# A mixture-of-experts stage whose first expert is fixed at compile time, with its weight loads, first splits and gather moved ahead of the router's ranking

## The chip, the core and the metric

The kernel runs on one core of one Trainium2 chip. The metric is the device time of one execution in microseconds (us). Lower is better. A measurement of this kernel is the median of a few executions.

## What is computed

The reference runs two layers over 256 tokens of width 1024 in float32. Each layer mixes four branches, merges them by gates, adds `merged @ w_out` to x, and then adds a feed-forward network. In layer 0 that is a dense SwiGLU; in layer 1 each token goes to its two best of eight experts:

```
t = h.reshape(B * S, D)
logits = (t @ router).astype(jnp.float32)
top_v, top_i = lax.top_k(logits, TOP_K)
top_w = jax.nn.softmax(top_v, axis=-1)
gates = jnp.sum(jax.nn.one_hot(top_i, N_EXPERTS) * top_w[..., None], axis=1)
for e in range(N_EXPERTS):
    out = out + gates[:, e:e + 1] * ((jax.nn.silu(t @ w1[e]) * (t @ w3[e])) @ w2[e])
```

An expert's w1 and w3 are 1024 x 3584 and its w2 is 3584 x 1024, so the eight experts bring 352 MB of weights, which are read once.

## The kernel before

Precision comes from splitting: ScalarE copies a float32 weight tile into a rounded part (`w_hi`), VectorE subtracts to get the rest (`w_lo`), and TensorE multiplies hi by hi, hi by lo and lo by hi.

**Work of the expert stage.** SyncE brings the weights as 336 loads of 1 MB into ten slots (`RAW`), eight in the arena and two in the ring. `ex.loads` lists them: for each of the 56 steps (7 steps of 512 hidden columns for each of 8 experts) two loads of w1 ("h1"), two of w3 ("h3"), and two of w2 of the step before. Each load makes two halves of 128x1024. ScalarE splits a half into one of six places (`AHEAD`), `split_half_hi`, line 616; VectorE makes its low part, `split_half_lo`, line 622; TensorE uses it (lines 1101, 1102, 1105 for experts at even positions). A place is split again only after TensorE has used it. SyncE loads into a slot again once the low parts of both its halves are made (line 705).

**Positions.** The eight experts are worked in an order that depends on the router. Positions 1, 3, 5 and 7 (`SMALL`) take the four experts with the fewest tokens: with at most 64 tokens, both parts of the tokens fit into one 128-wide tile and two matmuls do in place of three (lines 1054, 1057). Positions 0, 2, 4 and 6 take up to 128 tokens. If the fourth lightest expert has over 64 tokens or any has over 128, all engines branch to another path, `all_tokens`, instead of `gathered_experts`.

**What sets the order around the change.** Each engine works its instructions in the order written. In layer 1:

- SyncE issues the last `w_out` load, then the gain row of the second norm (line 688), waits for the whole new x (line 689), stores x to the output (line 691), waits for the experts' order (line 696), reads it, and only then issues the first expert load (line 709).
- VectorE adds the `w_out` product to x (line 1658), normalises (line 1622), makes the low part of h (line 1643), copies the logits (line 1968) and finds each token's two best experts (to line 1987).
- TensorE sums the choices into counts per expert ("most", lines 1040 and 1041) and into each token's place within its expert ("places", lines 1043 to 1045), with matmuls on old data between them that keep it busy (`keep_busy`, line 944).
- VectorE ranks the counts (`cnt`, lines 2008 to 2014), forms `most_i` (line 2015), which every engine reads to choose its path, copies the places (line 2017), makes the one-hot matrix from rank to position (line 2043) and the order `perm_i` (line 2049), moves the place of each token that didn't choose an expert out of range (`others`, lines 2051 to 2056), permutes the places to positions (`arrange`, lines 2039 and 2041), and makes the selection matrix of position 0 (`choose(0)`, line 1996).
- TensorE gathers the tokens of position 0 with that matrix: 32 matmuls into banks 5 and 7 (`gather`, line 1133). ScalarE and VectorE split the gathered tokens (`gathered_hi`, line 1492, and `gathered_lo`, line 2079), with the first halves of weights between: the first two after bank 5, the next four after bank 7. Then VectorE works out the tokens' gates (`weights`, lines 2022 to 2031, and a second `arrange`). TensorE waits for the split tokens (`hg_ready`) and starts the first step, "h1" of step 0.
- Within a step, TensorE transposes the hidden values (`turn_hidden`, line 1152). At the end of each expert, GpSimd adds its rows to the output in memory (line 766), which waits once for the store of x.

`const` is a table of constants loaded at the start; `want` in it says which rank stands at which position.

Of the kernel before, what the change touches and what calls it, by code (L numbers as in the profile page):

```python
# [46 lines left out]
SMALL = (1, 3, 5, 7)  # L47
FEW = 64
# [24 lines left out]
C_N = C_TOK + TT  # L73
# [4 lines left out]
def shape_constants():  # L78

    c = np.zeros((P, C_N), np.float32)  # L80
    c[:, C_ID:C_ID + P] = np.eye(P, dtype=np.float32)
    c[:, C_TRI:C_TRI + P] = np.triu(np.ones((P, P), np.float32), 1)
    pos = np.arange(T, dtype=np.float32)
    inv = (1.0 / (np.float32(10000.0) ** (np.arange(0, QK, 2, dtype=np.float32) / np.float32(QK)))).astype(np.float32)
    ang = (pos[:, None] * inv[None, :]).astype(np.float32)
    for t in range(TT):
        c[:, C_COS + 16 * t:C_COS + 16 * t + 16] = np.cos(ang[P * t:P * t + P])
        c[:, C_SIN + 16 * t:C_SIN + 16 * t + 16] = np.sin(ang[P * t:P * t + P])
    for g, w in enumerate((2, 4, 8, 16)):
        row = 1.0 / np.minimum(np.arange(T) + 1, w).astype(np.float32)  # L90
        c[64 * (g % 2):64 * (g % 2) + 64, C_INV + T * (g // 2):C_INV + T * (g // 2) + T] = row
    c[:, C_IOTA:C_IOTA + P] = np.arange(P)
    for t in range(TT):
        c[:, C_TOK + t] = np.arange(P * t, P * t + P)
    by_count = list(SMALL) + [p for p in range(E) if p not in SMALL]
    for r, p in enumerate(by_count):
        c[:, C_WANT + p] = r
    return c
# [111 lines left out]
def trunk_kernel(nc, x, norm1_g, w_in, w_gate, b_gate, w_branch, w_out, pool_w, pool_scale,  # L210
# [7 lines left out]
    with ExitStack() as ctx:  # L218
# [143 lines left out]
        token = const[:, C_TOK:C_TOK + TT]  # L362
        ones = sb("ones", [P, P])
# [297 lines left out]
        def _(sp):  # L661
# [27 lines left out]
            sp.wait_ge(x_part, 4 * (2 * L - 1))  # L689
            for t in range(TT):  # L690
                sp.dma_start(out[0, P * t:P * t + P, :], x_tok[:, t, :]).then_inc(x_stored, 16)
            values = {}
# [5 lines left out]
            for n, key in enumerate(ex.loads):  # L698
                j = n % RAW
                if n >= RAW:  # L700
                    for m in (2 * (n - RAW), 2 * (n - RAW) + 1):
                        if m in ex.whole:
                            sp.wait_ge(half_used, m + 1)
                        else:
                            wait_half_lo(sp, m)
                elif j >= MORE:

                    wait_freed(max(u for u in range(units) if u % SLOTS == j - MORE))
                sp.dma_start(raw_of(n), expert_drams(key, expert)).then_inc(raw_loaded[j], 16)
# [62 lines left out]
        def _(pe):  # L772
# [459 lines left out]

            pe.wait_ge(most_ready, 1)
# [3 lines left out]
            for c in range(2):  # L1237
                gather(0, c, 5 + 2 * c)
# [7 lines left out]
        def _(act_e):  # L1246
# [159 lines left out]
            for l in range(L):  # L1406
# [65 lines left out]
                if l == 0:  # L1472
                    ffn("dense", S_DENSE)
            act_e.wait_ge(diff_ready, 1)
# [29 lines left out]
            def gathered_experts():  # L1504
                gathered_hi(0, 0, 5)
                for m in range(2):
                    split_half_hi(m, m, None)
                gathered_hi(0, 1, 7)
                for m in range(2, AHEAD):
                    split_half_hi(m, m, None)  # L1510
# [50 lines left out]
            def all_tokens():  # L1561
                for m in range(AHEAD):
                    split_half_hi(m, m, None)
# [25 lines left out]
        def _(dve):  # L1589
# [376 lines left out]
            now = slice(1, E + 1)  # L1966
            wait_ready(dve, "logits")
# [21 lines left out]
            def choose(e):  # L1989

                for t in range(TT):
                    if e in SMALL:
                        last = ts(pick[:, t, :].rearrange("p (a n) -> p a n", a=2),
                                  iota[:, 0:FEW].unsqueeze(1).to_broadcast([P, 2, FEW]), place_p[:, t, e + 1:e + 2], None, ALU.is_equal)
                    else:
                        last = ts(pick[:, t, :], iota, place_p[:, t, e + 1:e + 2], None, ALU.is_equal)
# [9 lines left out]
            wait_ready(dve, "most")  # L2006
            counts = bank_of("most")
            step(stt(out=cnt, in0=iota[:, 0:E], scalar=1.0 / 16, in1=counts[:, 0:E], op0=ALU.mult, op1=ALU.add))
# [7 lines left out]
            wait_ready(dve, "places")  # L2016
            step(dve.tensor_copy(place[:, :, now], bank_of("places")[:, 0:TT * E].rearrange("p (t e) -> p t e", t=TT)))
# [16 lines left out]
            def arrange(n, src, dst):  # L2034

                if n > 0:
# [13 lines left out]
            others = chosen_p[:, :, now]  # L2050
            step(stt(out=others, in0=place[:, :, now], scalar=-2.0, in1=token.unsqueeze(2).to_broadcast([P, TT, E]),
                     op0=ALU.mult, op1=ALU.add))
            step(tt(others, others, counts[:, 0:E].unsqueeze(1).to_broadcast([P, TT, E]), ALU.add))
            step(ts(chosen[:, :, now], chosen[:, :, now], -1.0, 1.0, ALU.mult, ALU.add))
            step(tt(others, others, chosen[:, :, now], ALU.mult))
            step(tt(place[:, :, now], place[:, :, now], others, ALU.add))
            arrange(0, place, place_p)
            dve.wait_ge(sent, 2)
            choose(0)
# [43 lines left out]
            def gathered_experts():  # L2103
                gathered_lo(0, 0, 5)
                for m in range(2):
                    split_half_lo(dve, m, m)
                gathered_lo(0, 1, 7)
                for m in range(2, AHEAD):
                    split_half_lo(dve, m, m)
# [32 lines left out]
            def all_tokens():  # L2142
                for m in range(AHEAD):
                    split_half_lo(dve, m, m)
# [90 lines left out]
```

## Time and profile before

| | |
|---|---|
| time, median of 3 runs | 1530.13 us (1528.12 to 1530.63) |
| profiled execution, span from first to last instruction | 1526.3 us |
| its own time | not given apart from the span; the median lies 3.8 us above the span |
| busy, share of the span | TensorE 97%, VectorE 83%, ScalarE 72%, GpSimd 3% |
| mean granted TensorE clock | 0.994 |
| read from memory | 457.89 MB |
| the chain that ended last | PE 69%, DVE 21%, ACT 6% |

The profile is one execution on the chip. PE is TensorE's matmuls and PEld its weight loads, DVE is VectorE, ACT ScalarE, POOL GpSimd, and SP SyncE. A name with q (DVEq) is an engine's queue: register loads, branches and DMA issues stand there. A line number such as L622 is the line of the kernel. "x4" behind a group is the count of instructions in it; a bracket holds the idle time ahead of it and what ended that. Three stretches matter: the mixing and dense part up to about 594 us, the second norm and router from there to 634 us, and the experts from 634 us to the end.

### The profile page before, as it was taken

Reading aid. Unit: us, or ns where it says so; the run is one execution under the profiler, and the core shown is the slowest. Engines: PE = TensorE matmul, PEld = TensorE weight load, DVE = VectorE, ACT = ScalarE, POOL = GpSimd, SP = SyncE. Lnnn points to the kernel's source line nnn. Section 1 sums busy time; section 2 is a strip of 40 time slices with the busy share of each in tenths; the row PEclk is TensorE's granted clock in tenths of the full one; section 3 lists DMA queues with packets and bytes.
Section 4 is the critical chain, followed back from the end, with each engine's and each line's share of the span. In section 5 each row is a group of like instructions: output and inputs, shape, how many; then the busy total and the mean of one; then the engine's idle time right before and its main releaser. Section 6 shows DMA issues by size and latency. Waiting matters only on the chain.

```text
span 1526.3 us, 22553 instructions
## 1 busy us (share of the span) xinstructions
PE 1483.9 (97%) x8545; PEld 1266.8 (83%) x8545; DVE 1265.9 (83%) x1412; ACT 1099.5 (72%) x1315; POOL 42.0 (3%) x42
## 2 busy tenths in 40 slices
PE   8999999999999999899999999999999999999996
PEld 7999979999899997688777788777888777888774
DVE  5887775555587867798899998899998999989996
ACT  5685463333558663587799977899977899878995
POOL 4000000000000000000000000010000000000000
PEclk9999999999999999899999999999999999999999
DMA  9544445455354441599999999999999999999994
GB/s 279 195 163 169 139 182 198 178 188 194 136 196 153 180 166 69 239 421 421 409 406 421 421 415 417 361 406 421 416 420 412 349 422 421 414 422 384 376 421 152
DMA packets 65480, 463.63 MB, mean 304 GB/s; under 512 B 7530, under 2 KB 7766, under 8 KB 10070
## 3 DMA queue, kind: packets, MB, share of 16 engines
q1 hardware_dynamic: 63590, 457.22, 75.2%
q0 software_dynamic: 1728, 4.88, 1.9%
q8 instruction: 70, 1.15, 0.3%
q14 instruction: 44, 0.36, 0.1%
q10 hardware_dynamic: 48, 0.02, 0.0%
HBM read 457.89 MB, written 4.19 MB: 303 GB/s over the span
## 4 chain that ended last, share of the span: by engine, by line
PE 69%; DVE 21%; ACT 6%; issue 2%; DMA 1%; POOL 0%; SPq 0%; DVEq 0%; ACTq 0%
DVE w_lo L622 14%; PE bank L1101 10%; PE bank L1102 10%; PE bank L1105 10%; PE bank L796 9%; PE bank L797 9%; PE bank L798 9%; PE bank L1054 3%; PE bank L1057 3%; ACT w_hi L550 1%; ACT w_hi L616 1%; DMA ring<-in_w_in 1%; PE bank L1133 1%; DVE w_lo L558 1%; PE bank L849 1%
## 5 line engine op out<-in xcount | busy, mean ns | idle before, releaser
L622 DVE TENSOR_TENSOR w_lo<-arena,w_hi 128x1024 fp32r<-128x1024 f32 x527 | 617.3, 1216 | 38.6 <-ACT w_hi L616 33.4
L616 ACT ACTIVATE w_hi<-arena 128x1024 fp32r<-128x1024 f32 x527 | 531.5, 1054 | 69.7 <-PE bank L1105 63.5
L558 DVE TENSOR_TENSOR w_lo<-ring,w_hi 128x2048 fp32r<-128x2048 f32 x94 | 215.2, 2293 | 127.9 <-ACT w_hi L550 126.8
L796 PE MATMUL bank<-h_hi,w_hi 128*128 128x256 f32 x992 | 283.2, 285 | 1.9 <-DVE h_lo L1645 1.7
L797 PE MATMUL bank<-h_lo,w_hi 128*128 128x256 f32 x992 | 280.6, 283 | 0.0
L798 PE MATMUL bank<-h_hi,w_lo 128*128 128x256 f32 x992 | 280.6, 283 | 0.0
L550 ACT ACTIVATE w_hi<-ring 128x2048 fp32r<-128x2048 f32 x94 | 179.7, 1914 | 104.8 <-PE bank L798 79.8
L796 PEld LDWEIGHTS bank<-h_hi,w_hi 128*128 128x128 f32 x992 | 190.2, 192 | 4.1 <-issue 2.9
L797 PEld LDWEIGHTS bank<-h_lo,w_hi 128*128 128x128 f32 x992 | 190.3, 192 | 0.5
L798 PEld LDWEIGHTS bank<-h_hi,w_lo 128*128 128x128 f32 x992 | 190.2, 192 | 0.0
L1101 PE MATMUL bank<-w_hi,h_hi 128*128 128x512 f32 x448 | 177.3, 396 | 0.0
L1102 PE MATMUL bank<-w_hi,h_lo 128*128 128x512 f32 x448 | 174.7, 390 | 0.0
L622 DVE TENSOR_TENSOR w_lo<-ring,w_hi 128x1024 fp32r<-128x1024 f32 x129 | 152.6, 1216 | 9.3 <-ACT w_hi L616 8.0
L616 ACT ACTIVATE w_hi<-ring 128x1024 fp32r<-128x1024 f32 x129 | 131.6, 1054 | 16.9 <-PE bank L1105 14.7
L1105 PE MATMUL bank<-w_lo,h_hi 128*128 128x512 f32 x448 | 138.4, 390 | 0.6 <-DVE w_lo L622 0.6
L1054 PE MATMUL bank<-w_hi,h_hi 128*128 128x512 f32 x416 | 136.3, 409 | 0.0
L1057 PE MATMUL bank<-w_lo,h_hi 128*128 128x512 f32 x416 | 130.9, 396 | 0.8 <-DVE w_lo L622 0.8
L1105 PEld LDWEIGHTS bank<-w_lo,h_hi 128*128 128x128 f32 x448 | 83.8, 188 | 19.5 <-DVE w_lo L622 1.6
L1054 PEld LDWEIGHTS bank<-w_hi,h_hi 128*128 128x128 f32 x416 | 72.6, 188 | 30.9 <-issue 10.8
L1102 PEld LDWEIGHTS bank<-w_hi,h_lo 128*128 128x128 f32 x448 | 84.2, 188 | 16.7
L1101 PEld LDWEIGHTS bank<-w_hi,h_hi 128*128 128x128 f32 x448 | 84.2, 188 | 16.7
L1057 PEld LDWEIGHTS bank<-w_lo,h_hi 128*128 128x128 f32 x416 | 76.6, 188 | 22.6 <-DVE w_lo L622 6.7
(307 smaller groups left out, 2186.8 us busy)
## 6 DMA issues: line engine op xcount, KB each, us to landing
arena<-in_moe_w SPq DMA_DIRECT2D x270, 1024.0 KB, 13.0
ring<-in_moe_w SPq DMA_DIRECT2D x66, 1024.0 KB, 13.5
ring<-in_ffn_w SPq DMA_DIRECT2D x33, 1024.0 KB, 4.8
ring<-in_w_gate SPq DMA_DIRECT2D x32, 1024.0 KB, 4.8
ring<-in_w_in SPq DMA_DIRECT2D x15, 1024.0 KB, 6.3
ring<-in_w_branch SPq DMA_DIRECT2D x8, 1024.0 KB, 4.8
ring<-in_w_out SPq DMA_DIRECT2D x8, 1024.0 KB, 4.8
x_tok<-in_x SPq DMA_DIRECT2D x2, 512.0 KB, 4.0
```

Source lines behind the costliest of these rows:

```text
L550: nc.scalar.activation(w_hi[:, m % HI, :], raw, ACT.Copy).then_inc(hi_ready[m % HI], 1)
L558: nc.vector.tensor_tensor(w_lo[:, m % LO, :], raw, w_hi[:, m % HI, :].bitcast(F32), ALU.subtract)\
L616: nc.scalar.activation(half_hi[:, r % AHEAD, :], raw_of(n)[:, HALF * (m % 2):HALF * (m % 2) + HALF], ACT.Copy)\
L622: eng.tensor_tensor(half_lo[:, r % AHEAD, :], raw_of(m // 2)[:, HALF * (m % 2):HALF * (m % 2) + HALF], half_hi[:, r % AHEAD, :].bitcast(F3 ...
L796: pe.matmul(out_, a[0], b[0], start=start, stop=False)
L797: pe.matmul(out_, a[0], b[1], start=False, stop=False)
L798: return pe.matmul(out_, a[1], b[0], start=False, stop=stop)
L1054: pe.matmul(dst, both, w[:, cols], start=first(x), stop=False)
L1057: last = pe.matmul(dst, both, wl[:, cols], start=False, stop=final(x))
L1101: pe.matmul(dst, hi, w[:, cols], start=first(x), stop=False)
L1102: pe.matmul(dst, lo, w[:, cols], start=False, stop=False)
L1105: last = pe.matmul(dst, hi, wl[:, cols], start=False, stop=final(x))
```

## The change

`HEAD = 2` fixes expert 2 at position 0. Its count is raised in the ranking by a constant added from the table, so it ranks as the heaviest, and rank 7 now stands at position 0. With the first expert known:

```diff
-    by_count = list(SMALL) + [p for p in range(E) if p not in SMALL]
+    by_count = list(SMALL) + [p for p in range(1, E) if p not in SMALL] + [0]
+    c[:, C_TIE:C_TIE + E] = np.arange(E) / 16 + np.where(np.arange(E) == HEAD, 2 * T, 0)
...
             sp.dma_start(g_row, norm2_g[L - 1, :].partition_broadcast(P)).then_inc(g_row_loaded, 16)
-            sp.wait_ge(x_part, 4 * (2 * L - 1))
-            for t in range(TT):
-                sp.dma_start(out[0, P * t:P * t + P, :], x_tok[:, t, :]).then_inc(x_stored, 16)
-            values = {}
+            values = {0: HEAD}
...
             for n, key in enumerate(ex.loads):
                 j = n % RAW
+                if n == RAW:
+                    sp.wait_ge(x_part, 4 * (2 * L - 1))
+                    for t in range(TT):
+                        sp.dma_start(out[0, P * t:P * t + P, :], x_tok[:, t, :]).then_inc(x_stored, 16)
```

SyncE issues the first ten loads ahead of the store of x. TensorE's gather comes ahead of its wait for `most_ready` and its branch. ScalarE splits the first six halves behind the norm, ahead of its wait for the router:

```diff
+            for c in range(2):
+                gather(0, c, 5 + 2 * c)
             pe.wait_ge(most_ready, 1)
...
             most_tokens = pe.value_load(most_i[0:1, 0:1])
-            for c in range(2):
-                gather(0, c, 5 + 2 * c)
...
                 norm(l, "n2")
...
+            for m in range(AHEAD):
+                split_half_hi(m, m, None)
             act_e.wait_ge(diff_ready, 1)
...
             def gathered_experts():
                 gathered_hi(0, 0, 5)
-                for m in range(2):
-                    split_half_hi(m, m, None)
                 gathered_hi(0, 1, 7)
-                for m in range(2, AHEAD):
-                    split_half_hi(m, m, None)
```

VectorE makes the first two low parts ahead of its wait for the logits, makes the places and the selection matrix of position 0 ahead of the ranking (from `place` and column `HEAD + 1`, not from the permuted places), and spreads the other low parts:

```diff
             now = slice(1, E + 1)
+            for m in range(2):
+                split_half_lo(dve, m, m)
             wait_ready(dve, "logits")
...
             def choose(e):
 
+                at = place[:, :, HEAD + 1:HEAD + 2] if e == 0 else place_p[:, :, e + 1:e + 2]
...
             wait_ready(dve, "most")
+            wait_ready(dve, "places")
             counts = bank_of("most")
-            step(stt(out=cnt, in0=iota[:, 0:E], scalar=1.0 / 16, in1=counts[:, 0:E], op0=ALU.mult, op1=ALU.add))
+            step(dve.tensor_copy(place[:, :, now], bank_of("places")[:, 0:TT * E].rearrange("p (t e) -> p t e", t=TT)))
+            others = chosen_p[:, :, now]
+            step(stt(out=others, in0=place[:, :, now], scalar=-2.0, in1=token.unsqueeze(2).to_broadcast([P, TT, E]),
+                     op0=ALU.mult, op1=ALU.add))
+            step(tt(others, others, counts[:, 0:E].unsqueeze(1).to_broadcast([P, TT, E]), ALU.add))
+            step(ts(chosen[:, :, now], chosen[:, :, now], -1.0, 1.0, ALU.mult, ALU.add))
+            step(tt(others, others, chosen[:, :, now], ALU.mult))
+            step(tt(place[:, :, now], place[:, :, now], others, ALU.add))
+            choose(0)
+            step(tt(cnt, tie, counts[:, 0:E], ALU.add))
...
             arrange(0, place, place_p)
             dve.wait_ge(sent, 2)
-            choose(0)
             dve.wait_ge(most_ready, 1)
...
             def gathered_experts():
+                split_half_lo(dve, 2, 2)
                 gathered_lo(0, 0, 5)
-                for m in range(2):
-                    split_half_lo(dve, m, m)
+                split_half_lo(dve, 3, 3)
                 gathered_lo(0, 1, 7)
-                for m in range(2, AHEAD):
+                for m in range(4, AHEAD):
                     split_half_lo(dve, m, m)
                 weights()
```

The five steps of `others` and the copy of the places are removed where they stood. `all_tokens` loses the same first splits: all six on ScalarE, the first two on VectorE.

## Rows read from the trace of the kernel before

**Rows 1.** The page, the span in 40 equal slices: the DMA engines

```profile
DMA  9544445455354441599999999999999999999994
```

**Rows 2.** Who waited for an expert load (line 709), whole span: us, times

```profile
  ACT w_hi L616: 4.6, 9
```

**Rows 3.** Timeline, TensorE: gathers for positions 1, 3 and 7 (start, us)

```profile
692.40 1.83 PE L1133 MATMUL bank<-arena,shared8k 128*128 128x128 f32 x15
...
911.76 1.95 PE L1133 MATMUL bank<-arena,shared8k 128*128 128x128 f32 x16
...
1350.44 1.95 PE L1133 MATMUL bank<-arena,shared8k 128*128 128x128 f32 x16
```

**Rows 4.** Timeline, TensorE, from the places to the first transposes

```profile
624.66 0.37 PE L1045 MATMUL bank<-chosen,ones 128*128 128x8 f32 x2
...
629.25 5.47 PE L1133 MATMUL bank<-arena,shared8k 128*128 128x128 f32 x32 [2.73 <-DVE arena L1996]
634.47 0.47 PE L1101 MATMUL bank<-w_hi,h_hi 128*128 128x512 f32 x1
...
644.71 0.73 PE L1105 MATMUL bank<-w_lo,h_hi 128*128 128x512 f32 x2 [0.61 <-DVE w_lo L622]
...
646.66 0.39 PE L1101 MATMUL bank<-w_hi,h_hi 128*128 128x512 f32 x1
...
648.02 0.39 PE L1101 MATMUL bank<-w_hi,h_hi 128*128 128x512 f32 x1
...
652.37 0.66 PE L1152 MATMUL bank<-const,qk_raw 128*128 128x128 f32 x4
```

**Rows 5.** Timeline, VectorE, from the counts to the first low parts

```profile
624.47 0.16 DVE L2008 SCALAR_TENSOR_TENSOR prod<-const,bank 128x8 f32<-128x8 f32 x1 [0.71 <-PE bank L1041]
...
625.98 0.16 DVE L2017 COPY place<-bank 128x16 f32<-128x16 f32 x1
...
627.03 0.17 DVE L2051 SCALAR_TENSOR_TENSOR chosen_p<-place,const 128x16 f32<-128x16 f32 x1
...
628.06 0.29 DVE L2039 TENSOR_TENSOR prod<-prod,place 128x128 f32<-128x128 f32 x1
...
628.71 0.48 DVE L1996 TENSOR_SCALAR arena<-const,place_p 128x128 f32<-128x128 f32 x2
633.25 0.69 DVE L2079 TENSOR_TENSOR h_lo<-bank,h_hi 128x512 fp32r<-128x512 f32 x1 [4.06 <-ACT h_hi L1492]
...
637.07 4.62 DVE L622 TENSOR_TENSOR w_lo<-arena,w_hi 128x1024 fp32r<-128x1024 f32 x4
```

**Rows 6.** Register load and branches by line: min/median/max ns, first and last start

```profile
L2193 DVEq TENSOR_LOAD <-most_i x1: 544/544/544, 628.7 to 628.7; - x1
...
L2194 DVEq COMPARE_BRANCH  x2: 51/53/55, 629.3 to 1517.3; - x2
...
L1239 PEldq COMPARE_BRANCH  x2: 92/1703/3314, 632.0 to 1512.3; - x2
```

**Rows 7.** Windows: us, PE, PEld, DVE, ACT, POOL busy (x), PEclk, DMA share, GB/s

```profile
609.90:611.70 1.80, 0.00 (x0) 0.00 (x0) 1.62 (x4) 1.37 (x7) 0.00 (x0) 1.00 0.13 52
612.50:619.50 7.00, 6.64 (x30) 5.87 (x31) 4.21 (x11) 3.60 (x9) 0.00 (x0) 0.51 0.24 95
...
629.75:633.25 3.50, 3.50 (x19) 3.50 (x19) 0.00 (x1) 0.63 (x2) 0.00 (x0) 0.51 0.92 372
```

**Rows 8.** SyncE's issues (timeline), and landings of line 709 from 620 to 650

```profile
593.87 0.43 SPq L688 DMA_DIRECT2D prod<-in_norm_g  x1
...
628.10 4.07 SPq L709 DMA_DIRECT2D arena<-in_moe_w  x8
...
DMA to landing us min/median/max: 4.8/18.8/24.1
```

**Rows 9.** ScalarE behind the norm (timeline); VectorE before the logits (groups by line)

```profile
616.29 1.28 ACT L1475 ACT_TABLE_LOAD   x1
...
L1968 DVE COPY qk_raw<-bank 8x256 f32<-8x256 f32 x1 | 0.4, 412 | 3.1 <-PE bank L798 3.1
```

More of the change, by code:

```diff
@@ L47 @@
 SMALL = (1, 3, 5, 7)
+HEAD = 2
 FEW = 64
@@ L72 @@
 C_TOK = C_WANT + 8
-C_N = C_TOK + TT
+C_TIE = C_TOK + TT
+C_N = C_TIE + 8
 ARENA = 19040
@@ L362, in trunk_kernel @@
         token = const[:, C_TOK:C_TOK + TT]
+        tie = const[:, C_TIE:C_TIE + E]
         ones = sb("ones", [P, P])
@@ L1561, in all_tokens @@
             def all_tokens():
-                for m in range(AHEAD):
-                    split_half_hi(m, m, None)
                 for u in range(ex.halves):
@@ L1993, in choose @@
                         last = ts(pick[:, t, :].rearrange("p (a n) -> p a n", a=2),
-                                  iota[:, 0:FEW].unsqueeze(1).to_broadcast([P, 2, FEW]), place_p[:, t, e + 1:e + 2], None, ALU.is_equal)
+                                  iota[:, 0:FEW].unsqueeze(1).to_broadcast([P, 2, FEW]), at[:, t, :], None, ALU.is_equal)
                     else:
-                        last = ts(pick[:, t, :], iota, place_p[:, t, e + 1:e + 2], None, ALU.is_equal)
+                        last = ts(pick[:, t, :], iota, at[:, t, :], None, ALU.is_equal)
                 last.then_inc(pick_ready, 1)
@@ L2015, in _ @@
             ts(most_i[:, :], third[:, :], CAP / FEW, most[:, 0:1], ALU.mult, ALU.max).then_inc(most_ready, 1)
-            wait_ready(dve, "places")
-            step(dve.tensor_copy(place[:, :, now], bank_of("places")[:, 0:TT * E].rearrange("p (t e) -> p t e", t=TT)))
             def weights():
@@ L2049, in _ @@
             dve.tensor_copy(perm_i[:, :], perm).then_inc(perm_ready, 1)
[L2050 to L2056, printed above, removed]
             arrange(0, place, place_p)
             dve.wait_ge(sent, 2)
-            choose(0)
             dve.wait_ge(most_ready, 1)
@@ L2142, in all_tokens @@
             def all_tokens():
-                for m in range(AHEAD):
+                for m in range(2, AHEAD):
                     split_half_lo(dve, m, m)
```

## The prediction

> **What bounds the kernel now.** The slices first. From the seventeenth on, the DMA engines are busy 9 tenths of the time or more [rows 1], so the expert stage looks bound by its 352 MB, and 34 us of earlier loads look worth a lot. The second view, who waited for an expert load, says otherwise: ScalarE waited nine times, 4.6 us in all [rows 2]. The third view settles it. The gather for position 1 starts at 692.40, the one for position 3 at 911.76, the one for position 7 at 1350.44 [rows 3]. That is 219.36 us for the first pair of experts and 438.68 / 2 = 219.34 for each later pair, though the first pair began with empty slots. A stage fed by DMA would not repeat so. The engines set it, and what this change can win is how much earlier TensorE reaches a fixed point inside the first expert; everything behind moves by as much. I take the first transposes of hidden values, at 652.37 [rows 4].
>
> **What the chain up to 652.37 holds.** The timeline shows: places summed at 624.66 + 0.37 = 625.03; VectorE's ranking from 624.47; the selection matrix at 628.71; the gather from 629.25 after 2.73 us of idling; the first matmul of weights at 634.47; a stall for a low part before 644.71; the transposes [rows 4, 5]. Between 646.66 and 648.02 one half takes 1.36 us, and twelve halves lie between the first weights and the transposes: 16.3 us. From 634.47 they took 17.9, so 1.6 us are stalls and start-up: VectorE makes low parts without a pause from 634 us on and is late.
>
> **The change part by part.**
>
> *Loads.* SyncE issues ten loads from about 594.3, behind the gain row at 593.87, not from 628.10 [rows 8]. The ten took at most 24.1 us to land after issue, and the first of them 4.8, with nine behind it [rows 8]. So they go in order: the gain row isn't held up, the first load lands near 602, the tenth near 625. The ninth waits for VectorE's last `w_out` low part, which is made before the norm, and loses nothing, since the queue has eight loads to work on. The stores of x go behind, done near 628; the first who asks for them is GpSimd at the end of expert 0. Cost and gain by themselves: nothing.
>
> *ScalarE's six halves.* It is free at 616.29, where the table load for the router's exponential stands [rows 9]. Six, each a little shorter than VectorE's 1.16, end near 622.4, the table load near 623.7, and the exponential wasn't due before 623.8. Hidden. If that cover went, only `weights` would be later, which isn't due before 636.
>
> *Two low parts on VectorE.* It idles 3.1 us before the logits [rows 9]; two at 4.62 / 4 = 1.16 us [rows 5] take 2.3. The second needs ScalarE's second half, at 618.3, so they end near 619.8 against 620.45. Hidden, with 0.6 us to spare. Uncovered, the router would be later by the excess.
>
> *Selection matrix.* The copy of the places can start at 625.14 (625.03 and the 0.11 that VectorE took after the counts). 0.2 for it, then the five steps, 628.06 - 627.03 = 1.03: `choose(0)` at 626.4, not 628.71. TensorE followed by 0.54: the gather starts at 626.9, 2.3 us earlier, and its idle time shrinks from 2.73 to 0.4. It ran 5.47 us because the clock stood at 0.51, the lower level of 1.2 GHz, from 629.75 to 633.25 [rows 7]; at 2.4 GHz 16 such matmuls take 1.7 us (gather and successor of [rows 3], 1.95 with the last one's tail), so 32 take 3.4 and end at 630.3.
>
> *Behind the matrix.* What stood between 624.47 and 628.06 (3.59 us) is the same work in another order, with the matrix's 0.48 inside: `arrange` starts at 625.14 + 3.59 + 0.48 = 629.2 and takes 0.65, to 629.9. Here VectorE becomes the critical engine. Before, its register load began at 628.7 and the branch at 629.3 took 0.05 [rows 6], all under the wait for the gather. Now they are bare: 0.65 us, to 630.5. Then the third low part, 1.16, to 631.65, and the gathered low part, 0.69 [rows 5], to 632.35. ScalarE's gathered half is there by 629.6 and holds nobody. TensorE starts weights at 632.4, not 634.47: **2.1 us** earlier, having idled 2.1 us.
>
> *First expert.* By then five or six halves are ready. Before, `weights` and the seventh low part together took from 637.07 + 4.62 = 641.69 to about 644.65, 2.96 us. Now VectorE reaches them at 636.4, so the seventh is ready at 639.4; TensorE asks for it 6.7 halves after 632.4, at 641.5. The stall goes; of the 1.6 us I take 1.4 back and leave 0.2 for start-up. Together **3.5 us**: transposes at 648.9.
>
> *The clock.* After 1.8 us without matmuls (609.90 to 611.70) TensorE's clock was at 0.51 from 612.50 to 619.50, and after 2.73 us of idling at 0.51 for 3.5 us [rows 7, 4]. The new idle time of 2.1 us lies between these two, so I expect a drop again, this time behind it, on the first weights: 3.5 us at half speed lose 1.75. Before, the drop lay on the gather and cost little, since the weights' first load landed only near 632.9 anyway. Between no drop (0) and a drop (1.75) I take the drop: both nearest rows had one. I take the shorter of the two drops, since weights follow without a pause.
>
> *Router choice.* The reference on its inputs gives experts 0 to 7 counts of 24, 66, 80, 63, 60, 66, 95, 58. Expert 2 is not among the four lightest, so the fourth lightest stays 63 and the path stays `gathered_experts`. Position 0 costs the same whichever expert stands there.
>
> **Sum.** 2.1 + 1.4 - 1.75 = 1.75, about 1.8 us. The profiled span would be 1524.5; what lies around it is the same, and the median lies 3.8 above the span shown, so 1530.1 - 1.8 = **1528.3 us**.
>
> **Rivals.**
>
> 1. *No clock drop.* The 2.1 us fall so that the clock stays up, or the wait turns out shorter. For it: 2.1 is less than 2.73, and two gaps are few to judge by. Against: 1.8 us sufficed once. Gain 3.5: 1526.6 us.
>
> 2. *DMA was the bound after all.* Ten loads ahead are worth up to 10 x 2.5 = 25 us: 1505. For it: rows 1. Against: the equal periods.
>
> 3. *The branch.* VectorE or TensorE enters the gathered path at a bare moment now. TensorE's second branch, at 1512.3, took 3.31 us, its first, at 632.0, 0.09 [rows 6]. If an entry now costs 3.3 on the chain, the sum is 1.8 - 3.3: slower by 1.5 us, 1531.6. It decides from 1.8 us on; with no drop of the clock, from 3.5. Against: the entry lies just behind the branch, and it was short on both engines. The Trainium skill, page "Runtime: NRT & Kernel Launch", section on instruction fetch mechanics, says that a taken branch whose target isn't in the pages held must first fetch it; by that rule the exit branch pays, as the trace agrees, and the entry pays only if it is a jump or crosses a page, which is this rival.
>
> 4. *It does less than it says.* ScalarE or VectorE can't start behind the norm because loads land late or the logits come sooner, and the two early low parts push the router back as far as the rest brings it forward: no gain, 1530.
>
> **Chances.** Forecast (drop) 0.45; no drop 0.34; DMA 0.03; branch 0.06; nothing 0.12. A measurement can tell about 0.2%, 3.06 us, from no change. Faster by more than that: two thirds of the no-drop case, a little of the forecast, and DMA, 0.34. Slower by more: 0.05, where the branch comes with something else. Within: 0.61. The range takes in both clock cases with an error of one us, and no gain: 1525.6 to 1530.6.
>
> **What would show it.** In the changed trace: SyncE's ten issues from 594 us; ScalarE's six halves at 616 to 622 and the logits' copy still at 620.45; `choose(0)` near 626.4, gather 626.9 to 630.3 at clock 1.0; VectorE's branch near 630.4; weights from 632.4; clock 0.5 somewhere in 633 to 637; transposes near 650.6 (648.9 with no drop); no wait for a load; pairs still 219.35 us apart. It would be wrong if the norm's or the logits' rows came later under the loads, if VectorE's branch took microseconds, or if the pairs' period changed.

## The result, and the profile after

The changed kernel takes 1524.47 us (median of 5 runs, 1522.92 to 1525.81) beside 1530.31 us (5 runs, 1528.12 to 1532.22) for the kernel before. The ratio is 0.9967, 95% interval 0.9956 to 0.9977: 3.5 to 6.7 us faster. Repeated on another chip it was 1525.41 beside 1528.98, ratio 0.9974 (0.9963 to 0.9986): 2.1 to 5.7 us faster. The forecast was 1.8 us, 1528.3, with a range down to 1525.6. So the direction was right, the gain was about three times the forecast (5.8 us between the medians, 5 by the ratio; 4 by the ratio of the repeat), and both medians of the changed kernel lay outside the range.

The profiled execution of the changed kernel has a span of 1522.4 and took 1524.47, so 2.05 us lie around the span; the same 2.0 to 2.2 held in every execution measured. The one of before (span 1526.3) must have taken about 1528.4. Profile against profile the gain is 3.9 us.

The rows that answer to [rows 8] and [rows 9] come first, in the timeline of each engine (start, us, engine, line, operation):

```profile
595.21 0.43 SPq L692 DMA_DIRECT2D prod<-in_norm_g  x1
595.68 4.25 SPq L714 DMA_DIRECT2D arena<-in_moe_w  x8
604.96 0.80 SPq L714 DMA_DIRECT2D ring<-in_moe_w  x2
611.99 0.82 SPq L704 DMA_DIRECT2D out_y<-x_tok  x2
```

```profile
617.19 5.85 ACT L620 ACTIVATE w_hi<-arena 128x1024 fp32r<-128x1024 f32 x6
623.05 1.28 ACT L1482 ACT_TABLE_LOAD   x1
```

```profile
611.22 0.69 DVE L1659 TENSOR_TENSOR x_tok<-bank,x_tok 128x512 f32<-128x512 f32 x1 [0.67 <-PE bank L803]
...
618.40 2.35 DVE L626 TENSOR_TENSOR w_lo<-arena,w_hi 128x1024 fp32r<-128x1024 f32 x2
620.67 0.40 DVE L1971 COPY qk_raw<-bank 8x256 f32<-8x256 f32 x1
...
626.65 0.48 DVE L2000 TENSOR_SCALAR arena<-const,place 128x128 f32<-128x128 f32 x2
...
630.72 1.22 DVE L626 TENSOR_TENSOR w_lo<-arena,w_hi 128x1024 fp32r<-128x1024 f32 x1 [0.72 <-DVE place_p L2053]
631.86 0.68 DVE L2083 TENSOR_TENSOR h_lo<-bank,h_hi 128x512 fp32r<-128x512 f32 x1
```

The loads go out right behind the merge, and ScalarE splits six halves in a row without a wait for a load. On VectorE, the copy of the logits carries no wait any more: it starts when the second low part ends, and is held up by it. At 630.72 the bracket shows the 0.72 us of register load and branch, now in the open (0.65 in the prediction). On TensorE:

```profile
619.48 0.28 PE L803 MATMUL bank<-h_hi,act_lo 128*128 128x256 f32 x1
621.13 0.29 PE L782 MATMUL bank<-const,qk_raw 8*128 8x8 f32 x2 [1.38 <-DVE qk_raw L1971]
...
627.18 3.84 PE L1138 MATMUL bank<-arena,shared8k 128*128 128x128 f32 x32 [0.44 <-DVE arena L2000]
632.60 0.50 PE L1106 MATMUL bank<-w_hi,h_hi 128*128 128x512 f32 x1 [1.58 <-DVE h_lo L2083]
...
649.06 0.60 PE L1157 MATMUL bank<-const,qk_raw 128*128 128x128 f32 x4
```

The logits were summed by 619.76, 0.9 us ahead of their copy. The gather takes 3.84 us, not the 5.47 of [rows 4]. The first weights have VectorE's low part of the tokens as their releaser, after 1.58 us. No stall stands between them and the transposes. And the clock did not fall between 612 and 649 us, as the windows show (the columns of [rows 7]):

```profile
612.00:632.60 20.60, 14.66 (x98) 12.04 (x99) 16.63 (x56) 11.83 (x22) 0.00 (x0) 1.00 0.92 382
632.60:649.00 16.40, 16.40 (x72) 13.57 (x73) 16.16 (x23) 13.09 (x13) 0.00 (x0) 1.00 0.78 281
```

The pairs of experts still have one period: gathers for positions 1, 3 and 7 start at

```profile
689.00 1.95 PE L1138 MATMUL bank<-arena,shared8k 128*128 128x128 f32 x16
...
908.22 1.95 PE L1138 MATMUL bank<-arena,shared8k 128*128 128x128 f32 x16
...
1346.66 1.95 PE L1138 MATMUL bank<-arena,shared8k 128*128 128x128 f32 x16
```

219.22 us for the first pair and 438.44 / 2 for the later ones, against 219.36 and 219.34 in [rows 3]: the same period for all pairs, but 0.1 us shorter than before.

**Where 3.9 us come from.** Take VectorE's last addition to x as zero (609.87 before, 611.22 after). What lies ahead of it is not the change's work, though the loads are issued 15 us earlier than it: from the gain row of the norm to this addition it takes 16.01 us (595.21 to 611.22), before 16.00 (593.87 to 609.87). Its place in the span varied from 609.4 to 614.6 over the kernels profiled here. Then, in us:

| event | before | after | gained up to here |
|---|---|---|---|
| copy of the logits | 10.58 | 9.45 | 1.13 |
| selection matrix | 18.84 | 15.43 | 3.41 |
| first weights | 24.60 | 21.38 | 3.22 |
| first transposes | 42.50 | 37.84 | 4.66 |
| behind the transposes, to the end | 873.98 | 873.38 | 0.60 more |

4.66 + 0.60 - 1.35 (the later addition) = 3.9. The stretch from the last addition to the first transposes, 42.50 and 37.84, is the yardstick of the experiments.

### The profile page after: what moved, and what is told of

Read it like the earlier page. It is cut to its first block, busy times and chain, and to the rows that moved or that the text cites. A ratio compares the mean times of both kernels' runs of the same rounds, so it can differ in the third digit from the quotient of the medians.

```text
span 1522.4 us, 22495 instructions
## 1 busy us (share of the span) xinstructions
PE 1478.5 (97%) x8545; PEld 1262.5 (83%) x8545; DVE 1266.2 (83%) x1412; ACT 1100.9 (72%) x1315; POOL 86.1 (6%) x42
## 4 chain that ended last, share of the span: by engine, by line
PE 69%; DVE 21%; ACT 6%; issue 2%; DMA 1%; POOL 0%; SPq 0%; DVEq 0%; ACTq 0%
DVE w_lo L626 14%; PE bank L1106 10%; PE bank L1107 10%; PE bank L1110 10%; PE bank L801 9%; PE bank L802 9%; PE bank L803 9%; PE bank L1059 3%; PE bank L1062 3%; ACT w_hi L554 1%; DMA ring<-in_w_in 1%; ACT w_hi L620 1%; DVE w_lo L562 1%; PE bank L1138 1%; PE bank L854 1%
```

## The experiments

Each was timed against the kernel before on the same chip. Its median there was 1528.97 (35 runs) for the first four experiments, 1528.98 (19 runs) for the three kernels of the section on the clock held up and for the combined one, and 1529.46 (18 runs) for the other four. "Half clock in the norm" below means that TensorE's clock was at 0.5 in that profile for some microseconds between 612 and 620 us.

### The early matrix alone

```diff
+            sp.wait_ge(x_part, 4 * (2 * L - 1))
+            for t in range(TT):
+                sp.dma_start(out[0, P * t:P * t + P, :], x_tok[:, t, :]).then_inc(x_stored, 16)
             values = {0: HEAD}
+            sp.wait_ge(perm_ready, 1)
...
-            for m in range(AHEAD):
-                split_half_hi(m, m, None)
             act_e.wait_ge(diff_ready, 1)
...
-            for m in range(2):
-                split_half_lo(dve, m, m)
             wait_ready(dve, "logits")
```

The splits stand where the kernel before has them.

> The early selection matrix and gather stay, but the loads wait for the experts' order again, the store of x is ahead of them, and all first splits are back behind the gather. The theory that the first weights are set by the first load, its split and VectorE's low parts: the order is ready some 2.1 us later than in the kernel before (the matrix stands ahead of it), the loads start that much later, and the first low part, at 634.2 before, comes near 636.1. From the last addition to x to the first transposes (42.5 us before, 37.8 in the changed kernel) it takes about 44.4: slower than before by 2 us. The rival, that the matrix and gather were what held the kernel up: 2 us faster than before, with a stretch near 40.3.

Measured: 1530.47 us, ratio 1.001 (1.0001 to 1.0018), stretch 42.72. ScalarE's timeline shows what the matrix gained and lost:

```profile
632.01 0.60 ACT L1497 ACTIVATE h_hi<-bank 128x512 fp32r<-128x512 f32 x1 [5.04 <-PE bank L1138]
636.95 2.00 ACT L620 ACTIVATE w_hi<-arena 128x1024 fp32r<-128x1024 f32 x2 [4.33 <-DMA arena<-in_moe_w]
```

The gathered tokens are there at 632, and the first split then waits 4.33 us for its load. The early matrix by itself gives nothing; a little is lost, 1.5 us by the medians. The stretch missed its 44.4, because the logits' copy came 8.85 us behind the last addition in this profile and not 10.58. From the choice of experts (`chosen`, line 1986 before, 1989 in the changed kernel) to the transposes it takes 30.80 us, before 28.85: the 2 us of the theory. The rival falls.

### The early loads and splits alone

```diff
-            wait_ready(dve, "places")
             counts = bank_of("most")
-            step(dve.tensor_copy(place[:, :, now], bank_of("places")[:, 0:TT * E].rearrange("p (t e) -> p t e", t=TT)))
...
-            step(tt(place[:, :, now], place[:, :, now], others, ALU.add))
-            choose(0)
             step(tt(cnt, tie, counts[:, 0:E], ALU.add))
...
+            wait_ready(dve, "places")
+            step(dve.tensor_copy(place[:, :, now], bank_of("places")[:, 0:TT * E].rearrange("p (t e) -> p t e", t=TT)))
...
             dve.tensor_copy(perm_i[:, :], perm).then_inc(perm_ready, 1)
...
+            step(tt(place[:, :, now], place[:, :, now], others, ALU.add))
             arrange(0, place, place_p)
             dve.wait_ge(sent, 2)
+            choose(0)
```

TensorE gathers behind its wait for `most_ready`, as before, and the selection matrix is again built behind the whole order.

> The early loads and splits stay, but the ranking, order and permutation stand ahead of the selection matrix again, and the gather behind the wait for the branch's number. The theory of the engines' chain: the gather starts at the same distance behind the choice as before (5.7 us), the first weights follow when the gather ends, 32.7 on the clock of the kernel before without a drop of TensorE's clock and 34.5 with one, and the stall of 1.4 us is gone. The stretch from the last addition to the first transposes takes 39.3 to 41.1 us, so 1.4 to 3.2 us faster than before and 0.3 to 3.3 slower than the changed kernel. The rival, that the landed loads alone give the whole gain: the same time as the changed kernel, 5 us faster than before.

Measured: 1527.62 us, ratio 0.9996 (0.9987 to 1.0005), stretch 40.16, with half clock in the norm and again on the gather. It is inside what the chain gives (39.3 to 41.1), and 2.3 worse than the changed kernel's. The profiled stretch gains 2.3 on the kernel before, but over the runs no gain is left that the interval shows: its executions had more half clock than those before (mean 0.9925 against 0.9946). From the choice to the transposes it takes 27.38 us, 1.47 less than before: that is the stall of the seventh low part, and all that the landed loads give by themselves. So from the choice on the early matrix alone loses 1.95 us, the early loads alone gain 1.47, and both together gain 3.53 (28.85 to 25.32). The matrix pays only where the loads have landed.

### The loads behind the store of x

```diff
+            sp.wait_ge(x_part, 4 * (2 * L - 1))
+            for t in range(TT):
+                sp.dma_start(out[0, P * t:P * t + P, :], x_tok[:, t, :]).then_inc(x_stored, 16)
             values = {0: HEAD}
...
-                if n == RAW:
-                    sp.wait_ge(x_part, 4 * (2 * L - 1))
-                    for t in range(TT):
-                        sp.dma_start(out[0, P * t:P * t + P, :], x_tok[:, t, :]).then_inc(x_stored, 16)
```

> As the changed kernel, but the store of x is issued ahead of the ten loads again, so they start after the last addition to x, some 16 us later, and not after the last merge. The theory of the engines' chain: the first load lands near 617 on the clock of the kernel before, the second low part near 620.5, so the copy of the logits comes 0 to 1.2 us later than in the changed kernel and all the rest as there: 0 to 1.2 us slower than it. The rival, that the 34 us of lead in the slots are what pays (DMA is the bound somewhere later): about 3 us or more slower than the changed kernel, with a longer period between pairs of experts than 219.2.

Measured: 1528.38 us, ratio 1.0001 (0.9991 to 1.0011), stretch 41.57. By its size, 3.7 us of stretch, this is the rival's number, but not for its reason: the periods stay 219.2 and what is behind the transposes takes 873.75. The loss is ahead of the router. ScalarE's first split and VectorE's timeline:

```profile
619.65 2.00 ACT L620 ACTIVATE w_hi<-arena 128x1024 fp32r<-128x1024 f32 x2 [2.65 <-DMA arena<-in_moe_w]
```

```profile
620.74 2.36 DVE L626 TENSOR_TENSOR w_lo<-arena,w_hi 128x1024 fp32r<-128x1024 f32 x2 [2.63 <-ACT w_hi L620]
623.02 0.41 DVE L1970 COPY qk_raw<-bank 8x256 f32<-8x256 f32 x1
```

The load landed 2.65 us late for ScalarE, VectorE waited for the half, and the copy of the logits stood behind it: 12.17 behind the addition, 2.7 later than in the changed kernel. My 0 to 1.2 had the first load at 617 on the clock of the kernel before, 7.1 behind the addition; the split began 8.8 behind it. TensorE stood still for 3.33 us meanwhile, its clock was at 0.5 from 625.0 to 631.5, and from the choice to the matrix it took 1.0 more. So "the loads follow the last merge" pays as the cover of the early low parts, which were placed ahead of a wait that the router depends on.

### The gathered tokens ahead of the third low part

```diff
-                split_half_lo(dve, 2, 2)
                 gathered_lo(0, 0, 5)
+                split_half_lo(dve, 2, 2)
```

> As the changed kernel, but VectorE makes the gathered tokens' first low part ahead of the third low part of weights. If VectorE sets the first weights (the step on which the prediction rests), they start 1.15 us earlier, and the stretch from the last addition to the first transposes takes 36.7 in place of 37.8. The rival, that ScalarE's gathered half or TensorE's branch stands right behind it: under 0.4 us.

Measured: 1524.26 us, ratio 0.9972 (0.9963 to 0.9981), stretch 37.10 with half clock in the norm (38.17 in the changed kernel when it had that too, next section). From the matrix to the first weights it takes 4.82 us, in the changed kernel 5.95: 1.13 less.

```profile
629.06 3.84 PE L1138 MATMUL bank<-arena,shared8k 128*128 128x128 f32 x32 [0.42 <-DVE arena L2000]
633.34 0.50 PE L1106 MATMUL bank<-w_hi,h_hi 128*128 128x512 f32 x1 [0.44 <-DVE h_lo L2083]
```

TensorE's wait shrinks from 1.58 to 0.44, so VectorE's order sets the first weights, as the prediction's step had it.

### The changed kernel again, and the clock held up in both

The changed kernel was run once more, and both kernels with fillers: matmuls that nobody reads, in TensorE's waits, so that it doesn't stand still there. The filled changed kernel got:

```diff
+                if l == L - 1:
+                    wait_free(pe, ("n2", l, 3))
+                    for _ in range(14):
+                        pe.transpose(bank_of(("n2", l, 3))[:, 0:P], ident, ident)
                 norm_transposes(l, "n2")
...
                 gather(0, c, 5 + 2 * c)
+            for _ in range(14):
+                pe.transpose(bank[3][:, 0:P], ident, ident)
             pe.wait_ge(most_ready, 1)
```

The filled kernel before got the first of these, and in place of the second, `keep_busy(6)` made `keep_busy(16)` ahead of its gather.

> The changed kernel once more, on the same chip as the three beside it. The theory that the engines' chain gives 3.5 us and TensorE's clock the rest: the stretch from the last addition to the first transposes takes 37.8 us where the clock stays up and up to 3 us more where it falls, and the execution times spread with the mean granted clock, by some 0.8 us for each 0.001, as in the runs so far. The rival, that something outside that stretch got faster: what is behind the transposes (873.4 us, 874.0 before) gets shorter than 873.

> As the changed kernel, with 14 transposes of a constant in TensorE's wait for the norm and 14 in its wait for the gathered tokens' low part; nobody reads what they write, so their only effect is that TensorE doesn't stand still there. If the falls of the clock around the router cost time, they are gone: the profile shows no half clock between 600 and 660, the stretch from the last addition to the first transposes takes 37.6 to 37.9 in every state, and the median is 0.5 to 1.5 us under the changed kernel's. The rival, that the clock has no part in it: the same median within 0.3 us.

> As the kernel before, with the 14 transposes in the wait for the norm and ten more matmuls on old data in its wait for the selection matrix. The clock then stays up in both kernels, and the difference to the filled changed kernel is the chain alone: 3.5 us by the sum of the prediction without its clock term. The stretch takes 42.5 less 1.1 for the logits: 41.4 (the gather ends earlier too, but the first load holds the weights). The rival, that the falls of the clock were what the change removed: the filled kernel before is 3 us or more faster than the kernel before and within 2 us of the filled changed one.

Measured, with the events in us behind the last addition:

| kernel | median | ratio (95%) | logits | matrix | weights | transposes |
|---|---|---|---|---|---|---|
| changed, again | 1525.41 | 0.9974 (0.9963 to 0.9986) | 9.77 | 15.74 | 21.69 | 38.17 |
| changed, filled | 1525.64 | 0.9975 (0.9963 to 0.9987) | 9.46 | 15.43 | 21.37 | 37.84 |
| before, filled | 1528.06 | 0.9995 (0.9986 to 1.0005) | 8.57 | 16.85 | 22.09 | 40.48 |

No half clock is left in either filled kernel there; the repeated one had it from 614.5 to 617.9. Its wait for the norm was as long as that of the first profile. First the first profile's line, then the repeat's, whose transposes ran at half clock:

```profile
613.06 1.32 PE L794 MATMUL bank<-const,shared8k 128*128 128x128 f32 x8 [1.88 <-DVE shared8k L1623]
```

```profile
614.32 3.56 PE L794 MATMUL bank<-const,shared8k 128*128 128x128 f32 x16 [1.88 <-DVE shared8k L1623]
```

The filled changed kernel is no faster than the changed one, as the rival for it had it: a fall in the norm costs it 0.33 us of stretch, not the 0.5 to 1.5 that I expected, because the second low part holds up the logits' copy anyway. In the kernel before, nothing holds up the copy but the logits:

```profile
617.99 0.41 DVE L1972 COPY qk_raw<-bank 8x256 f32<-8x256 f32 x1 [1.29 <-PE bank L798]
```

The copy comes 8.57 behind the addition with the clock up, and came 10.58 behind it in the first profile, where half clock in the norm lasted 7 us. These 2.01 us are all that the falls cost in that profile (42.50 - 40.48 = 2.02, where 1.1 was expected): from the choice to the transposes it takes 28.84 with the clock up and 28.85 with the fall on the gather, so that one cost nothing. The median gained 0.9, which the interval doesn't tell from nothing.

Nor is the rival right that the clock explains the change: the filled kernel before is not 3 us faster than the kernel before, and between the filled two the stretch differs by 2.64. It consists of 2.31 for the matrix and 1.93 for the stalls on the way from weights to transposes, less 0.89 for the logits' copy and 0.71 between matrix and weights. From the choice on it is 28.84 and 25.31, 3.53 less. What is behind the transposes takes 873.30 in the repeated kernel, so the rival stated for it is out too. With the clock up the gather takes 3.84 us in the kernel before as well, and the first split, which waited for its load, sets its first weights:

```profile
626.81 3.84 PE L1137 MATMUL bank<-arena,shared8k 128*128 128x128 f32 x32 [0.48 <-DVE arena L2000]
631.51 0.47 PE L1105 MATMUL bank<-w_hi,h_hi 128*128 128x512 f32 x1 [0.86 <-ACT w_hi L616]
```

### A longer wait behind the gather

```diff
                 split_half_lo(dve, 2, 2)
-                gathered_lo(0, 0, 5)
                 split_half_lo(dve, 3, 3)
+                gathered_lo(0, 0, 5)
                 gathered_lo(0, 1, 7)
```

> As the changed kernel, but VectorE makes the third and the fourth low part ahead of the gathered tokens' first, so TensorE waits 1.15 us longer between gather and weights, 2.75 us in place of 1.6. If the wait alone lengthens, the first weights come 1.15 later and the stretch from the last addition to the first transposes takes 39.0 (37.84 in the changed kernel). If a wait of this length brings TensorE's clock down behind it, as 2.73 us did in the kernel before and as the prediction took for the changed one, the profile shows half clock on the first weights and the stretch takes 40.7.

Measured: 1527.31 us, ratio 0.9987 (0.9978 to 0.9996), stretch 41.85. The weights come 1.12 later, as expected, and the rest is the clock:

```profile
626.62 3.84 PE L1138 MATMUL bank<-arena,shared8k 128*128 128x128 f32 x32 [0.44 <-DVE arena L2000]
633.16 0.79 PE L1106 MATMUL bank<-w_hi,h_hi 128*128 128x512 f32 x1 [2.71 <-DVE h_lo L2083]
```

```profile
629.00:632.50 3.50, 1.45 (x14) 1.26 (x12) 2.75 (x5) 0.90 (x2) 0.00 (x0) 1.00 0.30 128
632.50:639.50 7.00, 6.34 (x15) 4.98 (x16) 6.19 (x15) 1.81 (x2) 0.00 (x0) 0.51 0.76 279
```

After 2.71 us of standing still the clock was at 0.51 for 7 us. The weights to the transposes took 19.35 us, 2.9 more than the 16.46 of the changed kernel. This is the clock term of the prediction, in the kernel where the wait is 2.71 us; it is larger than the 1.75 taken there, as the fall lasted 7 us and not 3.5.

### One low part ahead of the logits, and combinations

```diff
-            for m in range(2):
-                split_half_lo(dve, m, m)
+            split_half_lo(dve, 0, 0)
             wait_ready(dve, "logits")
...
+            split_half_lo(dve, 1, 1)
             dve.wait_ge(chosen_ready, 1)
```

> As the changed kernel, with one low part ahead of the logits and the second behind the choice. If the second early low part is what holds up the copy of the logits where the clock stays up, the copy comes 0.9 us earlier (8.6 us behind the last addition, 9.45 in the changed kernel) and the stretch takes 37.0 where the clock stays up. Where the clock is down in the norm, the logits themselves come later and the gain is 0.6 or less. The rival, that the low part behind the choice costs as much there: 37.8.

Measured: 1525.39 us, ratio 0.997 (0.9958 to 0.9981). With half clock in the norm, as in the repeated changed kernel (38.17), the stretch is 37.19 and the logits' copy comes at 8.82, not 9.77: 1.0 gained, more than the 0.6 that I allowed for that case. So the second low part holds up the copy behind this short fall too, and not only with the clock up.

> The changed kernel with three edits: the fillers (7 in the second wait), the gathered tokens' low part ahead of the third low part of weights, and only the first low part ahead of the logits, the second behind the choice, where VectorE waits 1.4 us for the places. By the rows of the changed kernel: 0.9 us for the logits' copy (620.67 where the logits are summed at 619.8), 1.1 for the tokens (measured), so the stretch takes 35.8, 2 us less than in the changed kernel. The rival, that the second low part behind the choice holds up the copy of the places: 36.2 or more.

Measured, with 14 fillers ahead of the norm, seven behind the gather, the tokens first and one early low part: 1521.54 us, ratio 0.9952 (0.9939 to 0.9965), stretch 35.96 with the clock up. The logits' copy comes at 8.58, in the filled changed kernel at 9.46.

> The combined kernel without its fillers: the gathered tokens first and one early low part. If the fillers only guard the clock, the stretch takes 35.9 with the clock up and some 36.2 to 37 with a fall in the norm, and the median lies 0 to 1 us above the combined kernel's; if the fillers do nothing, the same median. Against the kernel before: 5.5 to 7 us faster.

Measured, the same without fillers: 1524.26 us, ratio 0.9968 (0.9956 to 0.9981), stretch 36.43 with half clock in the norm. That is 4.9 us by the ratio, under the 5.5 to 7 expected. The profiles have the fillers worth 0.5 here; by the runs the two medians differ by more, but the intervals overlap.

The last kernel keeps the fillers ahead of the norm alone, and moves the end of the order behind the low parts:

```diff
-            tt(onehot, across(order), down(want), ALU.is_equal).then_inc(order_ready, 1)
...
-            arrange(0, place, place_p)
-            dve.wait_ge(sent, 2)
+            def rank_tail():
+
+                tt(onehot, across(order), down(want), ALU.is_equal).then_inc(order_ready, 1)
...
+                arrange(0, place, place_p)
+                dve.wait_ge(sent, 2)
...
             def gathered_experts():
                 gathered_lo(0, 0, 5)
                 split_half_lo(dve, 2, 2)
-                split_half_lo(dve, 3, 3)
                 gathered_lo(0, 1, 7)
-                for m in range(4, AHEAD):
+                for m in range(3, AHEAD):
                     split_half_lo(dve, m, m)
+                rank_tail()
                 weights()
```

> The combined kernel, with the experts' order and its permutation moved behind the first low parts (only the number that chooses the path stays ahead), and no filler behind the gather. If VectorE's chain sets the first weights even now, they start 0.6 to 0.7 us earlier, as TensorE's gather ends (19.45 behind the last addition before, 18.8 now), and the stretch takes 35.3. The rival, that the 1.5 us of work moved on VectorE makes the seventh low part late: a stall of its own ahead of the transposes and 35.9 or more.

Measured: 1522.97 us, ratio 0.9953 (0.9939 to 0.9966). The weights start at 18.67, 0.78 earlier than in the combined kernel, but the transposes at 35.61, only 0.35 earlier: half of it is lost again on the way, as the rival had it in part. By time it and the combined kernel are the same. Both beat the kernel before. The combined one also beats the changed kernel, by 3.9 us between the medians on one chip; the last one was not timed beside it.

## Why the prediction missed, by its own steps

**The engines set the expert stage, not DMA: held.** The pairs have one period with ten loads in hand, 219.22 us, and rival 2 (25 us) is out. That the period would stay at 219.35 was missed by 0.1 us.

**Loads cost nothing and only cover the splits: held**, and the loads behind the store show the price without the cover, 3.7 us of stretch.

**Two early low parts hidden, 0.6 us to spare: missed.** The slack of 3.1 us [rows 9] was measured behind a fall of 7 us. With the clock up the logits are there 0.9 us ahead of the copy, and with one early low part the copy comes 0.9 earlier (1.0 behind a short fall). The row was right, but it was taken at one level of the clock, and I read it as fixed. Rival 4 has this mechanism; it cost 0.9, not the whole gain.

**The matrix 2.3 us earlier: held** (5.19 us behind the choice before, 2.91 after). **First weights: 2.1 predicted**, 2.1 found from the choice on (10.95 to 8.86). **VectorE's branch: held**, 0.72 us. Rival 3 is out: the entry into the gathered path is not slow. **The stall of 1.4 us: held**, 1.44 (17.90 to 16.46).

So the sum without its clock term, 3.5 us, is what the engines' chain did from the choice on: 13.65 to 42.50 is 28.85 before, 12.52 to 37.84 is 25.32 after, 3.53 less.

**The clock term, a loss of 1.75: this is the step that failed.** I put the wait between gather and weights at 2.1 us, between two gaps behind which the clock had fallen [rows 7, 4], and took a fall. The wait was 1.58 us and no fall came, in either profile of the changed kernel. It was shorter because the gather was mis-sized: 3.84 us, not 3.4, while the weights came when the sum had them. The longer wait shows where the term belongs: at 2.71 us the clock fell. No run has a wait of 2.1 us there, so what that would have done is not shown. And the lower row that I leaned on, in the norm, isn't followed by a fall every time.

**The fall in the norm: put at nothing.** I took it as equal on both sides. The profile of the kernel before had 7 us of it, which made its copy of the logits 2.01 later; the first profile of the changed kernel had none, and lost 0.89 of that to the second low part. That leaves the first 1.13 of the table. It is luck of these two profiles: with the clock up in both, the change makes the copy 0.89 later.

**The base: mis-sized.** I laid 3.8 us around the span. It is 2.05; the other 1.75 lie between that execution and the median of its runs. With it the miss adds up: from 1530.13 - 1.75 = 1528.38 to 1524.47 are 3.91 us, of which 1.75 are the clock term, 1.13 the fall in the norm, 0.03 the chain, 0.60 what is behind the transposes and 1.75 the base, less 1.35 for the later addition.

The profiles don't agree on when the last addition comes, and half clock in earlier stages goes with it: windows of the early matrix alone, where the addition comes at 614.57, and of the filled kernel before, at 609.42.

```profile
220.00:225.00 5.00, 4.75 (x27) 4.79 (x28) 5.00 (x9) 4.46 (x6) 0.00 (x0) 0.66 0.02 3
411.00:420.00 9.00, 8.01 (x43) 7.40 (x42) 7.68 (x13) 4.83 (x10) 0.00 (x0) 0.62 0.08 11
```

```profile
220.00:225.00 5.00, 5.00 (x43) 4.99 (x43) 5.00 (x4) 3.07 (x3) 0.00 (x0) 1.00 0.24 62
411.00:420.00 9.00, 9.00 (x74) 8.98 (x75) 7.02 (x9) 5.29 (x6) 0.00 (x0) 1.00 0.37 140
```

The times go with the mean granted clock: of the kernel before's 72 executions beside the experiments, the 13 at 0.997 took 1527.1 us on average, the 19 at 0.993 took 1530.2. With such a spread a median of five can differ by 5.8 us and a repeat by 3.6 with the same two kernels, and the larger first gain is in part luck: the first five runs of the kernel before have a median of 1530.31, the later ones 1528.97 to 1529.46. The no-drop rival, 3.5 us, lies at the edge of the first interval and inside the second. Its chain and its clock on the first weights came true; it knew nothing of the norm either.

**Left open.** About 0.6 us behind the transposes. Of these, 0.38 lie between the gathers for positions 1 and 7 (692.40 to 1350.44 before, 689.00 to 1346.66 after), as the period is shorter. The first period is 219.21 with the early matrix alone too, whose loads are late, and 219.36 in the filled kernel before, so the lead of the loads isn't it. Its cause was not found. The whole of what is behind the transposes varied from 873.1 to 873.9 over the kernels that keep both parts of the change, so the rest of the 0.6 is within their spread.

## What to carry to other kernels

A step that is moved into another's idle time is as well hidden as that idle time is long at its shortest, and here that depended on TensorE's clock: cost the cover at both clocks. Where a step needs two results (a landed load, a router's result), shorten the way to both: neither half of this change alone gave a gain that the intervals show, and the early matrix alone made the kernel slower. And make the sum against the profiled execution's own time, then ask how far other executions stray from it, since the spread here was as large as the effect.

## What the runs showed of the hardware

TensorE's clock behind a gap: 1.58 us of standing still between gather and weights was followed by no fall in the profiles here, 2.71 us by half clock for 7 us, which cost 2.9 us, more than the wait itself. The length of the gap alone doesn't decide. In the norm every kernel without fillers waits 1.88 us; eight of the ten profiles of such kernels have half clock behind it, for 3 to 7 us, and two have none, and the changed kernel is on both sides. And what a fall costs depends on what it meets: 7 us in the norm cost 2.01 us where the logits were waited for, 3.5 us on the gather cost nothing where the first weights' loads and low parts came later anyway.

On a branch: TensorE's exit from the gathered path took 3.31 us, its entry 0.09 [rows 6], and VectorE's register load and entry together 0.72, bare. The Trainium skill, "Runtime: NRT & Kernel Launch", section on instruction fetch mechanics, has a taken branch pay for a fetch where its target is not held. TensorE's exit agrees with that. VectorE's second branch, at 1517.3, took 0.05 [rows 6], and no run here shows which targets were held. The entries were short, and the rival built on the rule didn't come true.
